# Attention on one core: the inverse sums are turned as a batch of the next job, and the split of the output weights is dealt over four exponentials

## The chip, the core and the metric

One core of a Trainium2 chip: TensorE (PE) multiplies and transposes into PSUM, VectorE (DVE), ScalarE (ACT) and GpSimd (POOL) compute, SyncE (SP) and POOL issue DMAs. The metric is the device time of one execution in microseconds, as the median of several. Engines run their own queues in order and wait on semaphores.

## The reference

One inference step of a decoder trunk of two layers, on 1024 prompt tokens and 8 x 4 sample tokens, model width 1024. Each layer mixes with four mixers (convolution A, dilated attention B, sparse attention C, gMLP D) of 256 channels each, then a SwiGLU channel mixer:

```python
def mixer_prompt(h, w_in, ...):
    (a_h, ..., b_q, b_k, b_v, c_q, c_k, c_v, c_qi, c_ki, c_wi, d_u, d_v) = split_proj(h, w_in)
    res = [dilated_prompt(qb, kb, vb, w, d) for (w, d) in DIL_PAIRS]
    out_b = merge_by_denominator([r[0] for r in res], [r[1] for r in res])
    out_c = dsa_prompt(qc, kc, vc, qi, ki, c_wi)          # softmax over 256 chosen keys
    ...
def finish(x, m, w_o, g_post_mix, g_pre_ffn, g_post_ffn, w_gate, w_up, w_down):
    x = x + rmsnorm(m @ w_o, g_post_mix)
    h = rmsnorm(x, g_pre_ffn)
    f = (jax.nn.silu(h @ w_gate) * (h @ w_up)) @ w_down
    return x + rmsnorm(f, g_post_ffn)
```

What matters here is softmax attention of the prompt in B and C (scores plus a bias or mask, exponential, division by the row's sum, times values) and the product m @ w_o that follows it.

## The kernel before

Per layer three stages run one after the other, with a barrier between: `mix_in` (projections, index scores, choice of keys), `attend` (attention of B and C, prompt and sample), `channel` (output projection and SwiGLU).

`attend` has 32 prompt jobs in order: mixer C, then B, and in each the blocks of 128 query tokens n = 7 down to 0, two head pairs p per block. Job j takes these steps:

- `score` (PE, L1619): queries times the keys of n + 1 blocks, for two heads, in pieces of up to 512 columns.
- `bias_scores` (DVE, L1879, L1884): adds mask or bias, keeps row maxima.
- `exps` (ACT, L1795): two exponentials of (n + 1) x 128 columns, with row sums.
- `invert` (DVE, L1891): reciprocal of the two sums, spread over 128 columns (`inv_rows`, in code `rep`).
- `turn` (PE, L1631): transposes the probabilities in batches of up to four 128 x 128 tiles, one batch into one bank, banks 2 and 3 in turn; `unload` (ACT, L1803) copies a batch to `probs_t`. A batch waits until the one two before it is unloaded.
- `values` (PE, L1643): values times transposed probabilities, into bank 4; then (L1646) the transposition of `inv_rows` into the other half of bank 4, which counts up `valued`.
- `keep_inverse` (ACT, L1842): copies that to `inv_cols`.
- `out` (DVE, L1897): product times `inv_cols` into `mT`.

They are skewed by hand: iteration j has the scores of job j, the values of job j - 2, the reciprocal of j - 1, the output of j - 2, the batches of j - 1 in steps of two batches, and the exponentials of j. The sample's attention (key transpositions L1660 and their copies L1811 and L1905, scores L1676, softmax L1825, transposition of its probabilities L1706 and L1708 with copies L1835 and L1939, values L1732, gathering L1744) is merged in: every step of both lists has an estimated time, the prompt's being the sum of costs times 1.9, and one list of `events`, sorted by time, is the order of all engines.

Before the last exponentials stands `split` (ACT, L1819 and L1820). The output weights w_o are multiplied in two parts, `wo_hi` (rounded) and `wo_lo` (the rest), and so is `mT` (`act_hi`, `act_lo`); `split` makes `wo_hi` and the first third of `act_hi` for row blocks 0 and 1, and POOL their `wo_lo` (L1605). SP loads the weights (L453) when the sample's output of both mixers is stored. `channel` begins with these products: eight of wo_hi[0] and act_hi (L2208), eight with act_lo (L2211, made by DVE, L2612), eight with wo_lo (L2213), then block by block with L2185, where PE waits for POOL's `wo_lo` of blocks 2 to 7 (L2563).

## Time and profile before

| | us |
|---|---|
| median of 3 runs | 3122.98 (3119.48 to 3125.42) |
| profiled execution, its own time | 3117.82 |
| its span, first to last instruction | 3116.0 |
| PE busy | 3014.4 (97%) |
| DVE, ACT, POOL busy | 1443.3, 1049.4, 734.7 |
| attention stage of the first layer | from 438 to 686 |
| granted TensorE clock, mean | 0.991 |

The profile is one execution. A timeline row gives start, length, engine, line, operation, output and inputs, shapes and count, and in brackets the idle time before it with what ended it. Rows of several instructions are merged. A matmul's end is modelled and overlaps the next one's start, so lengths on PE are better read from one start to the next.

### The profile page before, as it was taken

To read this page: it belongs to the slowest core of one execution; us is meant where nothing else is said; L and a number is where in the kernel's file an instruction comes from. 1 tells how busy PE (TensorE), PEld (TensorE's weight loads), DVE (VectorE), ACT (ScalarE), POOL (GpSimd) and SP (SyncE) were. 2 spreads that over 40 slices of the span, in tenths; PEclk is the share of its full clock that TensorE was granted. 3 is DMA by queue.
4 is the path that set the end of the run, shared out by engine and by line. 5 is a ranking of instruction groups with operands and counts; after the bars stand their busy time and mean duration, and the time that the engine had idled before them with its cause. 6 is when DMAs were issued, how large, how long until landed. Compare 5 with 4: busy or idle time off the path is not lost. (4 is left out here: it accounts for less than half of the span.)

```text
span 3116.0 us, 48843 instructions
## 1 busy us (share of the span) xinstructions
PE 3014.4 (97%) x19766; PEld 2645.1 (85%) x19766; DVE 1443.3 (46%) x3314; ACT 1049.4 (34%) x2058; POOL 734.7 (24%) x526
## 2 busy tenths in 40 slices
PE   8999999989999999999999999999999999999998
PEld 6777756669999999999966777665799999999997
DVE  5579675557611111123574887665574211111115
ACT  4266625554311111011332765355552111110112
POOL 4002031325312212143300200413352222122131
PEclk9999999999999999999999999999999999999999
DMA  6020135652211111121321111456511111111131
GB/s 191 26 63 28 56 139 176 220 200 70 71 48 48 42 47 48 48 65 52 120 77 34 54 38 51 179 173 227 178 58 60 48 41 48 48 48 42 47 117 56
DMA packets 254073, 263.55 MB, mean 85 GB/s; under 512 B 24993, under 2 KB 224570, under 8 KB 253850
## 3 DMA queue, kind: packets, MB, share of 16 engines
q1 hardware_dynamic: 233370, 189.11, 19.5%
q0 software_dynamic: 20480, 71.32, 6.6%
q8 instruction: 159, 2.61, 0.3%
q14 instruction: 64, 0.52, 0.1%
HBM read 229.73 MB, written 30.65 MB: 84 GB/s over the span
## 5 line engine op out<-in xcount | busy, mean ns | idle before, releaser
L2185 PE MATMUL ps<-act_hi,w_hi 128*128 128x352 f32 x2112 | 683.4, 324 | 5.6 <-DVE act_lo L2637 3.8
L2185 PE MATMUL ps<-act_lo,w_hi 128*128 128x352 f32 x2112 | 677.0, 321 | 0.0
L2185 PE MATMUL ps<-act_hi,w_lo 128*128 128x352 f32 x2112 | 676.7, 320 | 0.0
L2559 POOL TENSOR_TENSOR w_lo<-w_raw,w_hi 128x1024 fp32r<-128x1024 f32 x132 | 322.6, 2446 | 1023.7 <-ACT w_hi L2399 1023.6
L707 PE MATMUL ps<-w_in_slots,hT 128*128 128x256 f32 (+1 forms) x2048 | 450.9, 376 | 3.4 <-PEq L192 3.4
L707 PEld LDWEIGHTS ps<-w_in_slots,hT 128*128 128x128 f32 x2048 | 375.8, 193 | 59.7 <-issue 10.3
L2185 PEld LDWEIGHTS ps<-act_hi,w_hi 128*128 128x128 f32 x2112 | 396.2, 188 | 11.3 <-DVE act_lo L2637 5.9
L2650 DVE TENSOR_TENSOR a_raw<-ps,silu 128x352 f32<-128x352 f32 x120 | 62.9, 525 | 726.6 <-PE ps L2185 726.5
L2185 PEld LDWEIGHTS ps<-act_lo,w_hi 128*128 128x128 f32 x2112 | 396.8, 188 | 0.2
L2185 PEld LDWEIGHTS ps<-act_hi,w_lo 128*128 128x128 f32 x2112 | 396.0, 188 | 0.0
L2185 PE MATMUL ps<-a_hi,w_hi 128*128 128x352 f32 x1056 | 345.2, 327 | 0.0
L2185 PE MATMUL ps<-a_hi,w_lo 128*128 128x352 f32 x1056 | 340.0, 322 | 0.0
L2185 PE MATMUL ps<-a_lo,w_hi 128*128 128x352 f32 x1056 | 339.7, 322 | 0.0
L2399 ACT ACTIVATE w_hi<-w_raw 128x1024 fp32r<-128x1024 f32 x132 | 139.7, 1058 | 460.4 <-DMA w_raw<-in_w_down 287.7
L2447 ACT ACTIVATE silu<-ps 128x352 f32<-128x352 f32 x120 | 55.8, 465 | 675.8 <-PE ps L2185 675.8
L710 PE MATMUL ps<-hT,w_in_slots 128*128 128x352 f32 x768 | 229.7, 460 | 0.0
L1145 DVE TENSOR_SCALAR_CACHE_REDUCE mask_c<-score,sel_cand 128x1024 bf16<-128x1024 f32 x248 | 219.2, 940 | 0.5
L710 PEld LDWEIGHTS ps<-hT,w_in_slots 128*128 128x128 f32 x768 | 145.1, 190 | 80.9 <-issue 1.6
L2185 PEld LDWEIGHTS ps<-a_lo,w_hi 128*128 128x128 f32 x1056 | 199.2, 189 | 1.1
L2185 PEld LDWEIGHTS ps<-a_hi,w_hi 128*128 128x128 f32 x1056 | 198.1, 188 | 1.1
L2185 PEld LDWEIGHTS ps<-a_hi,w_lo 128*128 128x128 f32 x1056 | 198.5, 188 | 0.0
L938 ACT ACTIVATE mask_s<-xT,sel_cand 32x2080 bf16<-32x2080 f32 x62 | 125.3, 2021 | 32.6 <-DVE sel_cand L1150 32.4
(368 smaller groups left out, 4251.2 us busy)
## 6 DMA issues: line engine op xcount, KB each, us to landing
w_raw<-in_w_gate SPq DMA_DIRECT2D x44, 512.0 KB, 3.8
w_raw<-in_w_up SPq DMA_DIRECT2D x44, 512.0 KB, 3.8
w_raw<-in_w_down SPq DMA_DIRECT2D x44, 512.0 KB, 3.8
w_in_slots<-in_w_in SPq DMA_DIRECT2D x18, 1024.0 KB, 5.3
xpark<-xT SPq DMA_DIRECT2D x9, 1408.0 KB, 5.6
xT<-xpark SPq DMA_DIRECT2D x6, 1408.0 KB, 16.3
hT<-xpark SPq DMA_DIRECT2D x6, 1408.0 KB, 12.8
wo_raw<-in_w_o SPq DMA_DIRECT2D x16, 512.0 KB, 5.9
```

The source lines that it names most:

```text
L707: ins = pe.matmul(ps[:m, bank[i], 0:w], hT[:, k, cols(n)], W[:, g % 2, k, 0:w], start=(k == 0), stop=(k == KC - 1))
L710: ins = pe.matmul(ps[:, bank[i], 0:TH], W[:, g % 2, k, n * P:(n + 1) * P], hT[:, k, th * TH:(th + 1) * TH], start=(k == 0), stop=(k == KC ...
L938: act.activation(junk[x], score[x], ACT.Sign, bias=cand[:rows[x], at[x]].bitcast(F32), accum_out=count[:rows[x], at[x]]).then_inc(q["count ...
L1145: return dve.tensor_scalar(junk[x], score[x], value, None, ALU.is_ge, ALU.add, accum_out=acc)
L2185: ins = pe.matmul(bank(b), w, x, start=first and i == 0, stop=end and i == 2)
L2399: act.activation(w_hi[slot(j)][:, 0:K, :], w_raw[slot(j)][:, 0:K, :], ACT.Copy).then_inc(w_hi_done, 1)
L2447: act.activation(sg(f, th), bank(unit_bank(n)), ACT.Silu).then_inc(sg_done, 1)
L2559: pool.tensor_tensor(w_lo[slot(j)][:, 0:K, :], w_raw[slot(j)][:, 0:K, :], w_hi[slot(j)][:, 0:K, :].bitcast(F32), ALU.subtract).then_inc(w_ ...
L2650: dve.tensor_tensor(raw, bank(unit_bank(n)), sg(chunk(p_, i), th), ALU.mult).then_inc(mul, 1)
```

## The change

`inv_rows` of job j is no longer transposed at the end of `values(j)`. It becomes a batch of its own, numbered with the others ahead of the batches of job j + 1: it takes bank 2 or 3 in its turn, waits for the batch two before it and for `rep_done`, and ACT copies it to `inv_cols` in `unload`. `keep_inverse` and its semaphore go. `valued` is counted up by the last product. The steps are again of two batches, and `out` of the job before stands behind the first; the inverse has an estimated cost of 0.11 like any tile, so the merged order changes through the whole stage. `split` becomes four pieces: the two copies to `act_hi` ahead of the exponentials of jobs 28 and 29, those to `wo_hi` ahead of jobs 30 and 31. `wo_lo` of block 1 is made by POOL in `channel`.

```diff
+    batches = []
+    for j, (x, n, p) in enumerate(jobs):
+        batches += [(j - 1, None, 0, 1)] if j else []
+        batches += [(j, hh, a, min(4, n + 1 - a)) for hh in range(2) for a in range(0, n + 1, 4)]
+    batches.append((J - 1, None, 0, 1))
...
-        if j >= 2:
-            step("out", j - 2)
-        if 1 <= j <= J:
-            mine = batches_of[j - 1]
-            for e in range(0, len(mine), 2):
-                step("turn", *mine[e:e + 2], cost=0.11 * sum(batches[b][3] for b in mine[e:e + 2]))
+        mine = ([inverse_of[j - 2]] if j >= 2 else []) + (batches_of[j - 1] if 1 <= j <= J else [])
+        for e in range(0, len(mine), 2):
+            step("turn", *mine[e:e + 2], cost=0.11 * sum(batches[b][3] for b in mine[e:e + 2]))
+            if e == 0 and j >= 2:
+                step("out", j - 2)
...
-    events.insert(events.index(("exp", J - 1)), ("split",))
+    for i in range(4):
+        events.insert(events.index(("exp", J - 4 + i)), ("split", i % 2, i < 2))
...
-            for k in range(2):
-                pool.wait_ge(wo_split, k + 1)
-                pool.tensor_tensor(c.wo_lo[:, k, :], c.wo_raw[:, k, :], c.wo_hi[:, k, :].bitcast(F32), ALU.subtract)
+            pool.wait_ge(wo_split, 1)
+            pool.tensor_tensor(c.wo_lo[:, 0, :], c.wo_raw[:, 0, :], c.wo_hi[:, 0, :].bitcast(F32), ALU.subtract)
...
+                if hh is None:
+                    pe.wait_ge(rep_done, j + 1)
+                    pe.transpose(ps[:, 2 + b % 2, 0:P], rep[:, j % 2, :, :].rearrange("p h d -> p (h d)"), c.ident[:, :]).then_inc(turned, 1)
+                    return
+                pe.wait_ge(exped, 2 * j + hh + 1)
...
-                pe.wait_ge(rep_done, j + 1)
-                pe.transpose(ps[:, O_BANK, P:2 * P], rep[:, j % 2, :, :].rearrange("p h d -> p (h d)"), c.ident[:, :]).then_inc(valued, 1)
+                ins.then_inc(valued, 1)
...
+                if hh is None:
+                    if j >= 2:
+                        act.wait_ge(out_done, j - 1)
+                    act.activation(inv_cols[:, j % 2, :], ps[:, 2 + b % 2, 0:P], ACT.Copy).then_inc(unloaded, 1)
+                    return
...
-            def split():
+            def split(k, x):
                 act.wait_ge(q["pv"], NQ)
-                for k in range(2):
-                    act.wait_ge(c.wo_in[k], 16)
-                    act.activation(c.wo_hi[:, k, :], c.wo_raw[:, k, :], ACT.Copy).then_inc(wo_split, 1)
+                if x:
                     act.activation(c.act_hi[:, k, 0:TH], c.mT[:, k, 0:TH], ACT.Copy)
+                    return
+                act.wait_ge(c.wo_in[k], 16)
+                act.activation(c.wo_hi[:, k, :], c.wo_raw[:, k, :], ACT.Copy).then_inc(wo_split, 1)
...
-                    dve.wait_ge(valued, j - 1)
+                    dve.wait_ge(turned, inverse_of[j - 2] + 1)
...
-                dve.wait_ge(inv_kept, j + 1)
+                dve.wait_ge(valued, j + 1)
+                dve.wait_ge(unloaded, inverse_of[j] + 1)
...
-                if k >= 2:
-                    pe.wait_ge(wo_lo_done, k - 1)
+                pe.wait_ge(wo_lo_done, k)
...
-            for k in range(2, KC):
-                pool.wait_ge(wo_hi_done, k - 1)
+            for k in range(1, KC):
+                if k >= 2:
+                    pool.wait_ge(wo_hi_done, k - 1)
```

In the order of PE's instructions, near the end of the first layer's attention (jobs with n = 1 of mixer B; a count behind x is of instructions): before,

```order
L1643 MATMUL ps<-probs_t,v_b 64x128 x6
L1646 MATMUL ps<-ident,inv_rows 128x128
L1631 MATMUL ps<-ident,scores 128x128 x4
L1619 MATMUL ps<-xT,mT 128x128 x2
L1643 MATMUL ps<-probs_t,v_b 64x128 x4
```

and of the change, with what each waits for:

```order
L1653 MATMUL ps<-probs_t_0,v_b_0 64x128 x5
L1637 MATMUL ps<-ident,inv_rows_0 128x128 [waits at_rep_0,at_unloaded_0]
L1641 MATMUL ps<-ident,scores_0 128x128 [waits at_exped_0,at_unloaded_0]
L1641 MATMUL ps<-ident,scores_0 128x128
L1641 MATMUL ps<-ident,scores_0 128x128 [waits at_exped_0,at_unloaded_0]
L1641 MATMUL ps<-ident,scores_0 128x128
L1625 MATMUL ps<-xT,mT 128x128 [waits at_biased_0]
```

Here the inverse stands where it stood, but it now waits for an unloaded bank, and the second head's batch waits for its copy.

On ACT, at the very end of the stage, the last two jobs: before,

```order
L1803 ACTIVATE probs_t_0<-ps 128x256 [waits at_valued_0,at_turned_0] x2
L1795 ACTIVATE scores_0,row_sum_0<-scores_0,row_min_0 128x128 [waits at_rep_0,at_maxed_0]
L1795 ACTIVATE scores_0,row_sum_0<-scores_0,row_min_0 128x128
L1842 ACTIVATE inv_cols_0<-ps 128x128 [waits at_out_0,at_valued_0]
L1803 ACTIVATE probs_t_0<-ps 128x128 [waits at_valued_0,at_turned_0] x2
L1819 ACTIVATE wo_hi_63<-wo_raw_62 128x1024 [waits wo_in0,sm_pv_0]
L1820 ACTIVATE act_hi<-mT 128x352
L1819 ACTIVATE wo_hi_63<-wo_raw_62 128x1024 [waits wo_in1]
L1820 ACTIVATE act_hi<-mT 128x352
L1795 ACTIVATE scores_0,row_sum_0<-scores_0,row_min_0 128x128 [waits at_rep_0,at_maxed_0]
```

and of the change:

```order
L1817 ACTIVATE probs_t_0<-ps 128x256 [waits at_valued_0,at_turned_0] x2
L1835 ACTIVATE wo_hi_63<-wo_raw_62 128x1024 [waits wo_in0,sm_pv_0]
L1804 ACTIVATE scores_0,row_sum_0<-scores_0,row_min_0 128x128 [waits at_rep_0,at_maxed_0]
L1804 ACTIVATE scores_0,row_sum_0<-scores_0,row_min_0 128x128
L1813 ACTIVATE inv_cols_0<-ps 128x128 [waits at_out_0,at_turned_0]
L1817 ACTIVATE probs_t_0<-ps 128x128 [waits at_valued_0,at_turned_0] x2
L1835 ACTIVATE wo_hi_63<-wo_raw_62 128x1024 [waits wo_in1,sm_pv_0]
L1804 ACTIVATE scores_0,row_sum_0<-scores_0,row_min_0 128x128 [waits at_rep_0,at_maxed_0]
```

One `wo_hi` copy stands ahead of each of the last two pairs of exponentials in place of all four copies ahead of the last.

On ACT where the prompt goes over from mixer C to B and the sample's softmax of B falls (L1825, L1840 is its exponential; L1835, L1850 copy its turned probabilities): before,

```order
L1803 ACTIVATE probs_t_0<-ps 128x128 [waits at_valued_0,at_turned_0] x2
L1795 ACTIVATE scores_0,row_sum_0<-scores_0,row_min_0 128x1024 [waits at_rep_0,at_maxed_0]
L1795 ACTIVATE scores_0,row_sum_0<-scores_0,row_min_0 128x1024
L1825 ACTIVATE hT_49,sum_s_b_0<-hT_49,max_s_b_0 128x928 [waits sm_max_0]
L1835 ACTIVATE hT_49<-ps 128x512 [waits sm_qk_0,sm_p_turned_0]
L1835 ACTIVATE hT_49<-ps 128x512 [waits sm_p_turned_0]
L1835 ACTIVATE hT_49<-ps 32x128 [waits sm_p_turned_0]
```

and of the change:

```order
L1840 ACTIVATE hT_49,sum_s_b_0<-hT_49,max_s_b_0 128x928 [waits sm_max_0]
L1850 ACTIVATE hT_49<-ps 128x512 [waits sm_qk_0,sm_p_turned_0]
L1850 ACTIVATE hT_49<-ps 128x512 [waits sm_p_turned_0]
L1850 ACTIVATE hT_49<-ps 32x128 [waits sm_p_turned_0]
L1813 ACTIVATE inv_cols_0<-ps 128x128 [waits at_out_0,at_turned_0]
L1817 ACTIVATE probs_t_0<-ps 128x128 [waits at_valued_0,at_turned_0] x2
L1804 ACTIVATE scores_0,row_sum_0<-scores_0,row_min_0 128x1024 [waits at_rep_0,at_maxed_0]
```

The first two exponentials of 1024 columns stand behind the sample's copies instead of ahead of them.

## Rows read from the trace of the kernel before

**Rows 1.** The page, busy time of each engine.

```profile
PE 3014.4 (97%) x19766; PEld 2645.1 (85%) x19766; DVE 1443.3 (46%) x3314; ACT 1049.4 (34%) x2058; POOL 734.7 (24%) x526
```

**Rows 2.** By stretches: stretch and length, busy PE, PEld, DVE, ACT, POOL, clock, DMA.

```profile
600.00:650.00 50.00, 46.97 (x540) 29.58 (x536) 23.48 (x75) 25.34 (x58) 14.24 (x16) 1.00 0.84 292
650.00:686.00 36.00, 28.94 (x297) 18.72 (x293) 17.56 (x60) 21.49 (x66) 4.65 (x2) 0.90 0.27 92
```

**Rows 3.** Timeline of PE, end of the stage and first products of the next.

```profile
677.96 0.44 PE L1643 MATMUL ps<-probs_t,v_b 128*64 128x128 f32 x4 [0.57 <-ACT probs_t L1803]
...
680.92 0.86 PE L1631 MATMUL ps<-ident,scores 128*128 128x128 f32 x2 [2.26 <-ACT scores L1795]
...
685.97 2.69 PE L2208 MATMUL ps<-act_hi,wo_hi 128*128 128x352 f32 x8 [2.34 <-PEq L192]
```

**Rows 4.** Timeline of PE, an inverse ahead of transpositions.

```profile
660.10 0.33 PE L1646 MATMUL ps<-ident,inv_rows 128*128 128x128 f32 x1
660.27 1.04 PE L1631 MATMUL ps<-ident,scores 128*128 128x128 f32 x8
```

**Rows 5.** Timeline of PE, transpositions in a run, and an inverse ahead of scores.

```profile
552.76 1.04 PE L1660 MATMUL ps<-ident,ki_in 128*128 128x128 f32 x8
553.63 1.04 PE L1631 MATMUL ps<-ident,scores 128*128 128x128 f32 x8
...
601.66 0.33 PE L1646 MATMUL ps<-ident,inv_rows 128*128 128x128 f32 x1
601.92 0.92 PE L1619 MATMUL ps<-xT,mT 64*128 64x384 f32 x4
```

**Rows 6.** Timeline of PE, the four batches of a job with n = 5.

```profile
628.67 0.87 PE L1631 MATMUL ps<-ident,scores 128*128 128x128 f32 x6
630.10 0.84 PE L1631 MATMUL ps<-ident,scores 128*128 128x128 f32 x6 [0.56 <-ACT probs_t L1803]
```

**Rows 7.** Who waited for whom, 430 to 715 us: total us, times, longest.

```profile
PE ps L1631 <- ACT probs_t L1803: 6.6, 12, 0.7
```

**Rows 8.** Timeline of ACT, the copy of the inverse of rows 4.

```profile
660.47 0.28 ACT L1842 ACTIVATE inv_cols<-ps 128x128 f32<-128x128 f32 x1
```

**Rows 9.** Timeline of ACT, the end of the stage.

```profile
675.79 0.39 ACT L1795 ACTIVATE scores<-scores,row_min 128x128 f32<-128x128 f32 x1
...
677.39 0.44 ACT L1803 ACTIVATE probs_t<-ps 128x128 f32<-128x128 f32 x2
677.70 1.07 ACT L1819 ACTIVATE wo_hi<-wo_raw 128x1024 fp32r<-128x1024 f32 x1
678.65 0.51 ACT L1820 ACTIVATE act_hi<-mT 128x352 fp32r<-128x352 f32 x1
...
680.37 0.41 ACT L1795 ACTIVATE scores<-scores,row_min 128x128 f32<-128x128 f32 x1
```

**Rows 10.** Timeline of PE, transpositions of the sample's probabilities.

```profile
587.70 1.06 PE L1708 MATMUL ps<-ident,hT 128*128 128x128 f32 x8 [2.08 <-ACT hT L1835]
```

**Rows 11.** Timeline of ACT, a wide exponential and the sample's.

```profile
583.65 1.15 ACT L1795 ACTIVATE scores<-scores,row_min 128x1024 f32<-128x1024 f32 x1 [0.53 <-DVE row_min L1884]
...
585.93 1.05 ACT L1825 ACTIVATE hT<-hT,max_s_b 128x928 f32<-128x928 f32 x1
```

**Rows 12.** Timeline of SP, first load of output weights.

```profile
672.63 0.33 SPq L453 DMA_DIRECT2D wo_raw<-in_w_o  x1
```

**Rows 13.** DMA issues, 672 to 673 us: count, size, us to landing.

```profile
wo_raw<-in_w_o SPq DMA_DIRECT2D x1, 512.0 KB, 3.6
```

**Rows 14.** Groups by form, DVE, 685 to 690 and 691 to 698: busy, mean ns.

```profile
L2612 DVE TENSOR_TENSOR act_lo<-mT,act_hi 128x352 fp32r<-128x352 f32 x2 | 1.0, 522 | 1.2 <-PEq L192 1.2
...
L2612 DVE TENSOR_TENSOR act_lo<-mT,act_hi 128x352 fp32r<-128x352 f32 x3 | 7.8, 2639 | 4.8 <-ACT act_hi L2365 4.8
```

**Rows 15.** By stretches, as rows 2, around the seam.

```profile
679.00:680.00 1.00, 0.00 (x0) 0.00 (x0) 0.00 (x0) 1.00 (x3) 1.00 (x1) 0.56 0.00 0
...
689.00:690.00 1.00, 1.00 (x7) 1.00 (x7) 0.00 (x0) 0.00 (x0) 0.00 (x0) 0.82 0.99 385
```

More of the change, by code:

```diff
@@ L1407, in attend @@
     mx, nmx, sm = sb("row_max", [P, 2, 2, 2]), sb("row_min", [P, 2, 2]), sb("row_sum", [P, 2, 2])
-    in_, scored, biased, maxed, exped, turned, unloaded, rep_done, valued, inv_kept, out_done = (
-        s(f"at_{n}") for n in ("in", "scored", "biased", "maxed", "exped", "turned", "unloaded", "rep", "valued", "inv_kept", "out"))
+    in_, scored, biased, maxed, exped, turned, unloaded, rep_done, valued, out_done = (
+        s(f"at_{n}") for n in ("in", "scored", "biased", "maxed", "exped", "turned", "unloaded", "rep", "valued", "out"))
     order = "cb"
@@ L1414, in attend @@
     pieces_of = [[i for i, (jj, _, _) in enumerate(pieces) if jj == j] for j in range(J)]
-    batches = [(j, hh, a, min(4, n + 1 - a)) for j, (x, n, p) in enumerate(jobs) for hh in range(2) for a in range(0, n + 1, 4)]
-    batches_of = [[i for i, b in enumerate(batches) if b[0] == j] for j in range(J)]
+    batches = []
[3 more added lines that the diff above has]
+    batches.append((J - 1, None, 0, 1))
+    batches_of = [[i for i, b in enumerate(batches) if b[0] == j and b[1] is not None] for j in range(J)]
+    inverse_of = [i for i, b in enumerate(batches) if b[1] is None]
     O_BANK, K_BANK, S_BANK = 4, 5, 7
@@ L1572, in attend @@
     events = [e for _, e in sorted(sample + prompt, key=lambda te: te[0])]
-    events.insert(events.index(("exp", J - 1)), ("split",))
+    for i in range(4):
+        events.insert(events.index(("exp", J - 4 + i)), ("split", i % 2, i < 2))
+    assert [b for kind, *arg in events if kind == "turn" for b in arg] == list(range(len(batches)))
     assert events.index(("score", NFIRST - 1)) < min(i for i, e in enumerate(events) if e[0] == "turn")
@@ L1624, in turn @@
                 j, hh, a, nb = batches[b]
-                pe.wait_ge(exped, 2 * j + hh + 1)
                 if b >= 2:
@@ L1835, in copy_probs @@
                 act.activation(dst, src, ACT.Copy).then_inc(q["p_act"], 1)
-            def keep_inverse(j):
-                act.wait_ge(valued, j + 1)
-                if j >= 2:
-                    act.wait_ge(out_done, j - 1)
-                act.activation(inv_cols[:, j % 2, :], ps[:, O_BANK, P:2 * P], ACT.Copy).then_inc(inv_kept, 1)
             for kind, *arg in events:
@@ L1846, in _ @@
                     exps(*arg)
-                elif kind == "out":
-                    keep_inverse(*arg)
                 elif kind == "turn":
@@ L1856, in _ @@
                 elif kind == "split":
-                    split()
+                    split(*arg)
                 elif kind == "probs":
```

4 lines of the change are left out of this document (2 added, 2 removed).

## The prediction

> **What bounds the kernel now.** I read the page first: TensorE (PE) is busy 3014.4 of 3116.0 us [rows 1], so only what shortens PE's queue, or a wait in it, can shorten the program. The change lies in the attention stage (438 to 686 us in layer 0, 1978 to 2225 in layer 1) and in the seam to the channel stage. The table by stretches says that PE is not full there: 46.97 us of 50, then 28.94 of 36 [rows 2]. The timeline of PE shows what these 3 and 7 us are. In the body it is short waits of a transposition for the copy that empties its bank; at the end of the stage it is the chain exponential, transposition, copy, values, and one gap of 2.26 us behind the split of the output weights [rows 3]. Both are within reach of the change, and both layers show the same rows within 0.1 us, so I cost one layer and double it. Against a profiled execution of 3117.82 us and a median of 3122.98, everything below is in tenths.
>
> **1. The inverse's transposition moves.** Before, it stands between values and what follows. Ahead of another transposition it occupies PE for 0.17 us [rows 4], ahead of scores for 0.26 [rows 5]; amid others one takes 0.11 (eight from 552.76 to 553.63) [rows 5]. So entering a run of transpositions costs 0.06 and leaving it 0.1, and the 0.11 itself is merely moved. I counted the unbroken runs of transpositions in PE's order: 71 per layer before, 65 after. 6 x 0.16 = **-1.0 us**. VectorE's reciprocal, for which the transposition waits as before (rep_done), was issued a job earlier and is long done.
>
> **2. Jobs of four batches (n of 4 to 7).** The third batch needs the bank of the first. It starts 1.43 us after the first whatever the second's size (628.67 to 630.10) [rows 6], so PE stands 1.43 - 0.06 - 0.11 x tiles: 0.49 us at eight tiles, 0.60, 0.71, 0.82 at seven, six, five. The profile lists 12 such waits [rows 7] (6.6 us by its modelled ends; 8.4 by starts). With the inverse in front and steps of two batches, sample work falls between other pairs: from the order, nine full waits remain (6.2 us) and five short ones of 0.17 to 0.38 where the fourth batch now follows the second and third at once (1.3 us). 7.5 - 8.4 = **-1.0 us** (rounded; -0.5 if the profile's own sizes hold).
>
> **3. Jobs of two batches (n of 0 to 3) get a wait that they did not have.** Banks alternate by batch number, so now the inverse has one bank, head 0 the other, and head 1 needs the inverse's bank back. The path: transposition starts 660.10 [rows 4], ScalarE's copy starts 660.47 and lasts 0.28 [rows 8], PE goes on 0.13 after a copy's end (677.39 + 0.44 to 677.96) [rows 3, 9]. That is 0.78 us, against 0.17 + 0.11(n + 1) of work in front: PE stands 0.2, 0.3, 0.4, 0.5 us for n = 3, 2, 1, 0. Of the eight such jobs of mixer C, three have sample work between the heads and don't pay; the other five pay 1.9. Of mixer B's, the four with n of 3 and 2 pay 0.9. Queued behind the waiting transposition are PE's scores and values of the next job, and ScalarE's copy of head 1. **+2.8 us.** Bounds 1.5 (the copy's wait covered by issue gaps) to 3.5.
>
> **4. Around the sample softmax.** The sample events keep their estimated times, while every prompt job is now costed 0.11 x 1.9 longer, so sample work comes about a job earlier against the prompt by the end of the stage. Before, ScalarE runs the two 1024-wide exponentials (583.65, about 2.2 us) ahead of the sample's (585.93) and of the copies that PE awaits for 2.08 us [rows 10, 11]. In the new order both wide exponentials stand behind these copies. The 2.28 us are gone from in front of the sample's exponential (1.05), but so is what hid the finding of its maximum on VectorE: walking the new order with the old durations I get about 1.1 us of waits at these transpositions where 2.08 stood. **-0.9 us**, from -1.6 to 0.
>
> **5. The split of output weights.** Before: four activations in a row, 677.70 to 680.37, 2.67 us, ahead of the last exponential, and PE stands 2.26 for it [rows 3, 9]. Of these a wo_hi copy takes 0.95 (677.70 to 678.65), so an act_hi copy 0.38. After: one act_hi copy ahead of each of exponentials 28 and 29, one wo_hi copy ahead of 30 and 31. The loop there, exponential to exponential, takes 1.90 us (675.79 to the split's start at 677.70, where the last one would have begun) and is exactly what PE waits on, so the two 0.95 stay on the path. At most the two 0.38 are won: -0.8. In the same loop the inverse's copy now stands on ScalarE behind the exponential, and head 1's transposition waits for it: 0.2 for three jobs, +0.6. **-0.2 us**, from -1.3 (PE far enough ahead that the inverse's copy is never late) to +0.8. The weights are no new wait: they land 3.6 us after an issue at 672.63 [rows 12, 13], and the issue comes a job earlier now, while the first is wanted about 677.
>
> **6. wo_lo of row block 1 goes to the channel stage.** POOL has nothing to do there until ScalarE has split the next block, and PE wants the piece only behind its first 24 matmuls, of which eight alone take 2.69 us [rows 3]. What it meets is VectorE's act_lo: alone it lasts 0.52 us, beside POOL's subtractions 2.64 [rows 14]. The first act_lo then ends at 688.6 instead of 686.5; PE wants it when its first eight matmuls are through (685.97 + 2.69) [rows 3]: 688.66. **+0.2 us** as a margin, 0 to 0.7.
>
> By the Trainium skill (SBUF — State Buffer, "two separate sides") the pair of ports that VectorE and GpSimd share is an exclusive lock, and with two SBUF inputs on VectorE the later one is blocked for the whole instruction. The trace agrees in kind (2.64 against 0.52), and the rule speaks against this part: the first act_lo would end a whole subtraction and its own length later.
>
> **The sum:** -1.0 - 1.0 + 2.8 - 0.9 - 0.2 + 0.2 = -0.1 us a layer, -0.2 in all: **3122.8 us** beside the median of 3122.98. This kernel's measurement can tell some 0.2% from no change, 6 us; the forecast is no change. Extremes of the six terms don't come together; I take about 1.8 us a layer either way, and 2 us for the median of a few runs.
>
> **Rivals.**
> *The tail opens, faster.* If the gap of 2.26 us goes and none takes its place, PE's clock may not fall. It fell to half (1.2 GHz) inside that gap (0.56 in the stretch 679 to 680, so at about 679.1), and came back to 2.4 GHz only at about 689.4 (0.82 in 689 to 690), when PE had been full since 685.97; at half clock the first eight matmuls of the channel stage take 2.69 us instead of about 1.35 [rows 3, 15]. Then term 5 is -2.0 and the clock gives -1.4: 3.4 us a layer, 3116 us. Against it: 0.95 stays in front of both last exponentials, and the barrier leaves PE idle another 2.34 us anyway. 0.16.
> *Slower by the shared bank.* The mechanism of term 3 at its upper end in all sixteen small jobs, through the tail too (3.5 plus four times 0.4 instead of 0.2 for three, +1.0), and nothing won at the softmax (0 instead of -0.9): +2.6 a layer over the sum, 3128; it decides (over 0.2%) from 3.1 us a layer, where head 1 waits 0.6 instead of 0.4 on average. For it: PE's waits for ScalarE's copies are there already, 12 a layer [rows 7]; against: in the tail PE can turn the inverse while it waits for the exponential anyway. 0.2, of it half beyond 6 us.
> *The shared port.* If act_lo waits a whole subtraction and only then runs, it ends at 685.97 + 2.64 + 0.52 = 689.1, PE stands 0.5 us in either layer: 3123.6 us. 0.1, within no change. This is the result that the lock rule of the Trainium skill (same page and section) gives.
> *Nothing reaches PE.* The moved copies only trade places and terms 1 to 4 are absorbed by key transpositions: 3123, as the forecast. Part of its chance.
>
> **How the numbers follow.** Forecast 0.54, open tail 0.16 (about all of it faster), shared bank 0.2 (half of it slower by over 0.2%), shared port 0.1. So faster 0.16, same 0.74, slower 0.10. Range: from the open tail's 3116.5 to the shared bank's 3128, which leaves out about 1 in 10 on either side.
>
> **What would show it.** In the profile after: L1637 (inverse) with waits of L1641 on ScalarE's inv_cols of some 0.2 to 0.5 us in jobs with n under 4 (term 3); the 2.26 us gap near 680 gone and two or three gaps near 1 us at the two jobs before it (term 5); the 2.08 us wait of the sample's transpositions near 1 (term 4); wo_lo of block 1 right behind the barrier beside a first act_lo of over 2 us (term 6); clock at half from about 680 to 689 still. The forecast is wrong if PE's clock stays at full through the seam, or if head 1's waits are missing from the list.

## The result, and the profile after

| | us |
|---|---|
| before, median of 30 runs | 3119.76 (3116.52 to 3125.49) |
| after, median of 30 runs | 3124.07 (3121.91 to 3129.8) |
| ratio after to before | 1.0015, 95% interval 1.0009 to 1.0020 |
| span of the profiled execution, before and after | 3116.0, 3123.4 |

The changed kernel is slower by about 4.5 us, 0.15%: less than the 0.2% named in the prediction as telling from no change, yet outside the interval of the measurement, and not the 0.2 us gain that the sum gave. That the forecast time, 3122.8 us, lies only 1.3 us from the measured 3124.07 is luck: it was built on a median of three runs, 3122.98, which lies 3.2 us above the median of thirty. The page answers to [rows 1] with

```profile
PE 3029.6 (97%) x19766; PEld 2647.9 (85%) x19766; DVE 1450.5 (46%) x3314; ACT 1056.5 (34%) x2058; POOL 736.3 (24%) x526
```

PE's busy time is 15 us up with the same number of instructions, which is no guide to the 4.5: matmul ends are modelled, and at half clock the same products count for nearly twice (eight are listed as 2.69 us, at full clock as 1.52). So I compare the times between two fixed places in PE's order: "stage" is from PE's first scores product to its first product of the channel stage, "seam" from there to the first product of the dense loop behind the first 24 (L2185 before, L2192 after).

| layer | stage before, after | seam before, after | clock falls to half, before and after | clock is back |
|---|---|---|---|---|
| first | 247.72, 248.72 | 5.47, 6.80 | 679.1, 683.6 | 689.4, 693.9 |
| second | 246.61, 247.39 | 5.62, 6.95 | 2218.5, 2226.4 | 2228.8, 2236.7 |

Stage +1.0 and +0.8, seam +1.33 twice: 4.4 us, which is what the medians show. The other 3 us between the two spans lie in stages that the change does not touch (the first stage begins 1.14 us later, at 439.39 instead of 438.25). The clock was at half for 64.9 us of the span after and for 58.0 before, with the same 20.5 of it around the two seams; half of the 6.8 us between, 3.4, is about that 3. Such stretches come and go between profiled executions: over all kernels below, whose code is the same up to there, the first stage begins anywhere from 437.60 to 439.39.

First the stage. Who waited for whom, 430 to 715 us, after (PE's rows; total us, times, longest):

```profile
PE ps L1653 <- DVE mT L1904: 2.2, 5, 0.7
PE ps L1641 <- ACT probs_t L1817: 2.1, 7, 0.4
PE ps L1715 <- DVE hT L1946: 1.5, 1, 1.5
...
PE ps L1641 <- ACT inv_cols L1813: 1.1, 6, 0.3
PE ps L1669 <- ACT hT L1825: 1.0, 3, 0.3
PE ps L1717 <- ACT hT L1850: 0.9, 1, 0.9
PE ps L1641 <- ACT scores L1804: 0.7, 2, 0.4
```

and before, of the waits for mT:

```profile
PE ps L1643 <- DVE mT L1897: 1.1, 2, 0.7
```

The 6.6 us for probs_t of [rows 7] are 2.1, and the 2.26 us of [rows 3] are two waits for scores of 0.35. Two new rows stand in their place, the inverse's copy (inv_cols) and VectorE's copy of the sample's probabilities (hT L1946), and the waits for mT have doubled. PE's timeline in a job with n = 0 shows the first:

```profile
588.64 0.30 PE L1637 MATMUL ps<-ident,inv_rows 128*128 128x128 f32 x1
588.77 0.29 PE L1641 MATMUL ps<-ident,scores 128*128 128x128 f32 x1
589.30 0.33 PE L1641 MATMUL ps<-ident,scores 128*128 128x128 f32 x1 [0.24 <-ACT inv_cols L1813]
```

From head 0 to head 1 it takes 0.53 us where 0.11 are work: 0.42 of standing, though the bracket, which goes by a modelled end, says 0.24.

The table takes every row of PE's timeline in the second layer's stage, gives it the time from its start to the next row's (its own wait included), and sums by kind. "Big" are jobs with n of 4 to 7, "small" those with n of 0 to 3, "tail" the last four jobs.

| PE's time in the stage, second layer | before | after | difference |
|---|---|---|---|
| inverses outside the tail | 5.77 | 4.43 | -1.34 |
| values, scores outside the tail | 34.36, 43.61 | 34.92, 43.29 | +0.24 |
| transpositions, big jobs of C and B | 17.09, 17.56 | 15.69, 16.94 | -2.02 |
| transpositions, small jobs of C and B | 4.90, 3.52 | 7.00, 4.25 | +2.83 |
| sample probabilities' transpositions | 5.81 | 6.12 | +0.31 |
| key transpositions | 51.40 | 52.48 | +1.08 |
| everything in the tail | 10.08 | 10.02 | -0.06 |

In the first layer key transpositions differ by +0.37 only. By the list of waits little of either is waiting: for the gathered pages 3.4 us before and 3.9 after in the second layer (4.5 and 4.6 in the first), for ScalarE's copies of keys 0.3 and 1.0, but a wait of 0.9 for VectorE's copy of keys is gone. Most of the difference lies in the lengths of the transpositions themselves, and no run here takes it apart.

Now the seam. PE, after:

```profile
685.17 0.48 PE L1637 MATMUL ps<-ident,inv_rows 128*128 128x128 f32 x1
688.11 2.69 PE L2215 MATMUL ps<-act_hi,wo_hi 128*128 128x352 f32 x8 [2.46 <-PEq L192]
690.91 2.71 PE L2218 MATMUL ps<-act_lo,wo_hi 128*128 128x352 f32 x8
693.42 1.65 PE L2220 MATMUL ps<-act_hi,wo_lo 128*128 128x352 f32 x8
694.91 0.33 PE L2192 MATMUL ps<-act_hi,wo_hi 128*128 128x352 f32 x1
```

Before, the second group of eight began 2.48 us behind the first and the third 1.71 behind the second; now 2.80 and 2.51. VectorE and POOL at the same place:

```profile
688.11 3.17 DVE L2619 TENSOR_TENSOR act_lo<-mT,act_hi 128x352 fp32r<-128x352 f32 x2 [1.27 <-PEq L192]
```

```profile
688.10 2.38 POOL L2570 TENSOR_TENSOR wo_lo<-wo_raw,wo_hi 128x1024 fp32r<-128x1024 f32 x1 [5.64 <-POOLq L192]
```

Two act_lo in 3.17 us where they took 0.96: the first, 0.53 us before, now lasts 2.74 and ends at 690.85, 0.4 us behind POOL's end. PE stands 0.32 for it (2.80 - 2.48). The other 1.0 us is clock. By stretches (clock is the third number from the end):

```profile
683.00:684.00 1.00, 0.69 (x2) 0.28 (x2) 0.70 (x1) 0.73 (x5) 0.00 (x0) 0.81 0.00 0
693.00:694.00 1.00, 1.00 (x6) 1.00 (x5) 0.14 (x1) 1.00 (x3) 0.48 (x1) 0.57 1.04 418
```

It fell inside the tail, at 683.6, and was back at 693.9, 5.74 us into the channel stage; before it was back 3.39 us into it ([rows 15], 0.82 in 689 to 690). The stretch at half clock is 10.24 us long in both; it only lies 2.35 us later against the channel stage. PE works through that time at 1.2 instead of 2.4 GHz (eight products in 2.48 instead of 1.36 us, see before_fill), so half of the 2.35 us is lost, less half of the 0.32 in which it stood: 1.02. With the 0.32 that is the 1.33.

### The profile page after: what moved, and what is told of

Read it like the earlier page. It is cut to its first block and busy times, and to the rows that moved or that the text cites. A ratio compares the mean times of both kernels' runs of the same rounds, so it can differ in the third digit from the quotient of the medians.

```text
span 3123.4 us, 48975 instructions
## 1 busy us (share of the span) xinstructions
PE 3029.6 (97%) x19766; PEld 2647.9 (85%) x19766; DVE 1450.5 (46%) x3314; ACT 1056.5 (34%) x2058; POOL 736.3 (24%) x526
## 5 line engine op out<-in xcount | busy, mean ns | idle before, releaser
L2192 PE MATMUL ps<-act_hi,w_hi 128*128 128x352 f32 x2112 | 683.5, 324 | 5.5 <-DVE act_lo L2644 3.8
L2192 PE MATMUL ps<-act_lo,w_hi 128*128 128x352 f32 x2112 | 677.0, 321 | 0.0
L2192 PE MATMUL ps<-act_hi,w_lo 128*128 128x352 f32 x2112 | 676.7, 320 | 0.0
L2192 PEld LDWEIGHTS ps<-act_hi,w_hi 128*128 128x128 f32 x2112 | 396.1, 188 | 11.1 <-DVE act_lo L2644 5.9
L2192 PEld LDWEIGHTS ps<-act_lo,w_hi 128*128 128x128 f32 x2112 | 396.8, 188 | 0.2
L2192 PEld LDWEIGHTS ps<-act_hi,w_lo 128*128 128x128 f32 x2112 | 395.9, 187 | 0.0
L2192 PE MATMUL ps<-a_hi,w_hi 128*128 128x352 f32 x1056 | 345.2, 327 | 0.0
L2192 PE MATMUL ps<-a_hi,w_lo 128*128 128x352 f32 x1056 | 339.9, 322 | 0.0
L2192 PE MATMUL ps<-a_lo,w_hi 128*128 128x352 f32 x1056 | 339.6, 322 | 0.0
L2192 PEld LDWEIGHTS ps<-a_lo,w_hi 128*128 128x128 f32 x1056 | 199.1, 189 | 1.1
L2192 PEld LDWEIGHTS ps<-a_hi,w_hi 128*128 128x128 f32 x1056 | 198.1, 188 | 1.1
L2192 PEld LDWEIGHTS ps<-a_hi,w_lo 128*128 128x128 f32 x1056 | 198.5, 188 | 0.0
```

The costliest lines, as they stand in the source:

```text
L2192: ins = pe.matmul(bank(b), w, x, start=first and i == 0, stop=end and i == 2)
```

## The experiments

Times are medians of 11 runs (own_first_fill: 5) beside runs of the kernel before on the same chip; the ratio is to those. "Stage" and "seam" as above, both layers.

| kernel | us, before beside it | ratio, 95% interval | stage | seam | clock back, us into the channel stage |
|---|---|---|---|---|---|
| before | | | 247.7, 246.6 | 5.47, 5.62 | 3.4, 3.7 |
| after | 3124.07, 3119.76 | 1.0015 (1.0009 to 1.0020) | 248.7, 247.4 | 6.80, 6.95 | 5.7, 6.1 |
| lo_back | 3123.19, 3120.06 | 1.0009 (1.0000 to 1.0019) | 248.5, 247.3 | 6.35, 6.67 | 5.3, 6.0 |
| block_split | 3126.56, 3120.06 | 1.0020 (1.0011 to 1.0029) | 249.4, 248.7 | 6.44, 6.76 | 5.0, 5.7 |
| dealt_only | 3119.38, 3120.06 | 0.9999 (0.9990 to 1.0008) | 247.2, 246.6 | 5.25, 5.69 | 2.9, 3.9 |
| inverse_only | 3124.87, 3120.06 | 1.0017 (1.0008 to 1.0026) | 248.8, 249.9 | 6.10, 5.38 | 4.8, 3.2 |
| same_times | 3125.49, 3119.85 | 1.0015 (1.0006 to 1.0024) | 251.0, 252.9 | 5.88, 5.98 | 3.7, 4.0 |
| out_first | 3123.25, 3119.85 | 1.0009 (1.0000 to 1.0018) | 248.2, 247.4 | 6.98, 7.17 | 6.2, 6.6 |
| before_fill | 3117.20, 3119.85 | 0.9991 (0.9982 to 1.0000) | 246.8, 247.0 | 3.92, 3.92 | never half |
| after_fill | 3123.70, 3119.85 | 1.0011 (1.0002 to 1.0020) | 247.5, 247.1 | 6.78, 7.01 | 5.7, 6.4 |
| fill_gap | 3120.16, 3121.11 | 0.9995 (0.9986 to 1.0004) | 247.0, 246.3 | 5.47, 5.46 | 3.6, 4.1 |
| own_bank | 3118.57, 3121.11 | 0.9992 (0.9983 to 1.0001) | 245.5, 244.9 | 5.98, 6.03 | 4.5, 4.6 |
| dealt_first_fill | 3112.88, 3121.11 | 0.9975 (0.9966 to 0.9984) | 246.1, 245.3 | 3.92, 3.93 | never half |
| own_first_fill | 3112.12, 3121.11 | 0.9964 (0.9950 to 0.9978) | 245.7, 244.6 | 3.91, 3.94 | never half |

**wo_lo of block 1 back in the attention stage (lo_back).** The changed kernel with

```diff
-            pool.wait_ge(wo_split, 1)
-            pool.tensor_tensor(c.wo_lo[:, 0, :], c.wo_raw[:, 0, :], c.wo_hi[:, 0, :].bitcast(F32), ALU.subtract)
+            for k in range(2):
+                pool.wait_ge(wo_split, k + 1)
+                pool.tensor_tensor(c.wo_lo[:, k, :], c.wo_raw[:, k, :], c.wo_hi[:, k, :].bitcast(F32), ALU.subtract)
```

> The changed kernel with one part undone: wo_lo of row block 1 is again made by POOL in the attention stage, behind the last split. It asks what the seam's 1.33 us a layer are. By one theory (two causes): the wait of PE for the first act_lo goes (0.32 us a layer, 688.11 + 2.48 to 690.91 in the changed kernel), but the clock still comes back only near 693.8, because it fell late (683.8 instead of 679.1): 0.6 us in all below the changed kernel, seam (first L2215 to first L2192) near 6.5. By the rival (one cause): it is the stand of PE at 690.6 that held the clock down, and without it the clock is back 3.4 us after the stage begins, as before: seam 5.5 us, 2.6 us in all below the changed kernel.

PE's timeline of this kernel:

```profile
687.85 2.69 PE L2216 MATMUL ps<-act_hi,wo_hi 128*128 128x352 f32 x8 [2.46 <-PEq L192]
690.33 2.55 PE L2219 MATMUL ps<-act_lo,wo_hi 128*128 128x352 f32 x8
692.68 1.68 PE L2221 MATMUL ps<-act_hi,wo_lo 128*128 128x352 f32 x8
```

The second group is 2.48 us behind the first again, so the stand of 0.32 came from POOL's subtraction beside act_lo. The clock came back at 693.2 all the same. Seam 6.35 and 6.67 are near the 6.5 of the first theory; the rival's 5.5 is not there. The stand is one part of the seam's loss, and the smaller one. (The time is 0.9 us below the changed kernel's by medians, with intervals that overlap: the reading rests on the rows.)

**The split in one piece again (block_split).** The changed kernel with

```diff
-        events.insert(events.index(("exp", J - 4 + i)), ("split", i % 2, i < 2))
+        events.insert(events.index(("exp", J - 1)), ("split", i // 2, i % 2 == 1))
```

> The changed kernel with one part undone: the four copies of the split stand together ahead of the last exponential again; the inverse with the probabilities and wo_lo of block 1 in the channel stage stay. By the theory that the clock pays for the opened tail: a gap of about 2.3 us comes back in the tail and the clock falls there, near 680, and is back about 3.4 us after the channel stage begins, so the seam is near 5.8 us (0.32 for act_lo kept) instead of 6.8, while the tail is 0.5 to 1 us longer: total within 1 us of the changed kernel. By the rival, that the seam's loss comes from the shared port alone, the seam stays at 6.8 us and the tail's loss is added: 1 to 2 us slower than the changed kernel.

Slower than the changed kernel by 2.5 us by medians, 1.6 by the ratios (1.0020 and 1.0015), whose intervals overlap. The stage is longer by 0.7 and 1.3 us in the profile, which points to a dealt split worth some 1 us a layer once the inverse is moved. The seam is shorter by 0.36 and 0.19 only, not by 1. Neither account fits whole: the tail's loss is as the rival said, and the clock, though the gap is back, fell at 682.2 and not near 680 as the theory had it.

**The dealt split alone (dealt_only).** The kernel before with the same four insertions as the changed kernel.

> The kernel before with one part of the change: the split's four copies dealt over the last four exponentials, nothing else. By the theory: the 2.26 us gap is replaced by shorter ones, some 1 us a layer is won in the tail, the clock falls later and comes back later, 1 us a layer is lost in the first 24 matmuls of the channel stage: within 1 us of the kernel before. By the rival, that the clock has nothing to do with the split: seam unchanged at 5.5 us and 2 us faster than before in all.

PE's timeline of this kernel shows what stands where one gap of 2.26 us stood:

```profile
677.71 0.86 PE L1632 MATMUL ps<-ident,scores 128*128 128x128 f32 x2 [0.85 <-ACT scores L1796]
679.32 0.69 PE L1644 MATMUL ps<-probs_t,v_b 128*64 128x128 f32 x4 [0.75 <-DVE mT L1899]
...
681.87 0.69 PE L1644 MATMUL ps<-probs_t,v_b 128*64 128x128 f32 x4 [0.75 <-DVE mT L1899]
685.32 2.69 PE L2210 MATMUL ps<-act_hi,wo_hi 128*128 128x352 f32 x8 [2.35 <-PEq L192]
```

0.7 us faster by medians, not to be told from none; the stage is 0.5 and 0.05 us shorter, the seam as before. The gap is dealt out with the copies; both copies of wo_hi still stand ahead of exponentials that PE waits for. The clock fell 7.4 and 6.4 us ahead of the channel stage (before: 6.9 and 6.5), so my account that a dealt split makes it fall late is wrong.

**The inverse alone (inverse_only).** The changed kernel with both edits above, so only the inverse's move is left.

> The kernel before with one part of the change: the inverse turned and kept like a batch of probabilities; the split in one piece and wo_lo of block 1 in the attention stage as before. By the theory that the attention stage's loss is made ahead of the tail (waits of head 1 for the inverse's copy, and a new 1.5 us wait at the sample's probabilities in place of the 2.08 us one): the stage is 1.5 to 1.9 us longer than before, seam at 5.5 us, 3 to 4 us slower than before in all. By the rival, that the inverse's move is even and the loss belongs to split and seam: within 1 us of before.

4.8 us slower by medians: the whole loss of the change, so the rival is out. The stage is longer by 1.1 and 3.3 us. (In the second layer the clock was also at half from 2143.2 to 2146.6, up to 1.7 of its 3.3.) The seam did not stay at 5.5 as expected: it is 6.10 in the first layer, with the clock's fall 5.4 us ahead of the channel stage instead of 6.9, and 5.38 in the second. So the clock can fall later with the moved inverse alone, without the dealt split and without act_lo's wait.

**The planner's old times (same_times).**

```diff
-            step("turn", *mine[e:e + 2], cost=0.11 * sum(batches[b][3] for b in mine[e:e + 2]))
+            step("turn", *mine[e:e + 2], cost=0.11 * sum(batches[b][3] for b in mine[e:e + 2] if batches[b][1] is not None))
```

> The changed kernel, but the planner counts no cost for an inverse's transposition, as before, so the sample attention's events keep their old places against the prompt's. It asks whether the 1.65 us a layer that the kernels with the moved inverse lose ahead of the tail come from the new merge of the two rows of events (term 4 of the prediction, which promised a gain) or from the banks and copies themselves (terms 2 and 3). By the theory of the merge: the stage up to the fourth values from the end comes back from 237.0 to about 236, 2 us in all below the changed kernel. By the theory of the banks: within 1 us of the changed kernel, with the waits for inv_cols still there.

1.4 us above the changed kernel by medians, same ratio: the 2 us that the theory of the merge promised are not there, though the interval does not exclude them. The waits for inv_cols are there (four, 0.8 us), and the small jobs of C take 7.1 us as in the changed kernel, not 4.9: their loss is not the merge's. The big jobs of C take 17.6 and 17.1 us, no less than before (16.9 and 17.1) and not 16.0 and 15.7 as in the changed kernel, so in mixer C the gain in four-batch jobs does hang on the merge. Around the softmax nothing comes back: one wait of 2.1 and one of 0.5 us stand where the changed kernel has 0.9, 0.2 and 1.5. (The transpositions there took 6.56 and 6.94 us instead of 6.12, but part of that is clock.) The stage in this one profile is longer mostly because the clock also fell in its middle, right behind the wait of 2.1 (590.9 to 594.3, 2133.7 to 2143.9); the kernel before has the same wait there and kept its clock, which no run here explains.

**VectorE multiplies before it inverts (out_first).** In the loop over steps of the changed kernel:

```diff
-        if 1 <= j <= J:
-            step("rep", j - 1)
...
                 step("out", j - 2)
+                if j <= J:
+                    step("rep", j - 1)
```

> The changed kernel with VectorE's reciprocal of a job moved behind the multiplication (out) of the job before it instead of ahead of it. It asks who holds up the values: the trace shows 10 waits of the values for mT, 4.4 us, in the changed kernel, and VectorE doing a reciprocal of 0.95 us right ahead of the mT. By the theory that the reciprocal's place costs them: these waits go to under 1.5 us, and 2 to 3 us are won in all. By the rival, that the wait is that for ScalarE's copy of the inverse (the multiplication now needs it a bank later): the waits stay, within 1 us of the changed kernel.

The waits of the values for mT fell from 2.2 us a layer to 0.4, and a wait of 0.7 for ScalarE's copies took half of their place. The stage is 0.5 and 0.0 us shorter, the time 0.8 us by medians, 1.9 by the ratios, whose intervals overlap; 2 to 3 were expected. The reciprocal did hold up the multiplication, but with it out of the way PE waited for ScalarE's copies and exponentials instead.

**The clock kept up, kernel before (before_fill).** On PE, 20 unused transpositions ahead of the last job's head 0, 6 ahead of the last values, and 10 behind the last inverse (the first of the three is shown):

```diff
+            def fill(n):
+                for _ in range(n):
+                    pe.transpose(ps[:, 6, 0:P], c.ident[:, :], c.ident[:, :])
...
+                if (j, hh) == (J - 1, 0):
+                    fill(20)
```

> The kernel before with 36 transpositions of the identity into an unused bank added on PE at the end of the attention stage: 20 in the 2.26 us gap, 6 in the 0.75 us one, 10 behind the last inverse. They compute nothing that is used. It measures what the clock costs at the seam. By the theory that the half clock is the price of the idle tail: the clock stays full or falls later than 679, the first 24 matmuls of the channel stage take 3.9 us instead of 5.5 and the last transpositions 0.4 instead of 0.86, 2 us a layer, 4 us in all faster than before. By the rival, that the clock falls anyway in the barrier's 2.3 us: it falls near 685 and comes back near 695, the 24 matmuls take 7 us or more, and the kernel is 2 to 3 us slower than before.

```profile
683.54 1.25 PE L1625 MATMUL ps<-ident 128*128 128x128 f32 x10
686.04 1.52 PE L2219 MATMUL ps<-act_hi,wo_hi 128*128 128x352 f32 x8 [1.25 <-PEq L192]
687.40 1.44 PE L2222 MATMUL ps<-act_lo,wo_hi 128*128 128x352 f32 x8
688.68 1.44 PE L2224 MATMUL ps<-act_hi,wo_lo 128*128 128x352 f32 x8
```

The seam is 3.92 us in both layers: 1.55 and 1.70 won by 36 products that compute nothing. The rival, a clock that falls in the barrier anyway, is ruled out for a barrier of 1.25 us behind work. The whole is 2.65 us faster by medians, with an interval that reaches 1, and less than the 4 expected. The stage is 0.9 us shorter in one layer and 0.4 longer in the other: the seam carries nearly all of the gain.

**The clock kept up, changed kernel (after_fill).** The same helper, 3 behind each of the inverses of the jobs third and second from last, 6 ahead of each of the last two values, 10 behind the last inverse: 28 in all (the expectation's 31 is a miscount; the trace has 28).

> The changed kernel with 31 such unused transpositions of the identity on PE in the last three jobs of the attention stage: 3 behind each of two inverses, 6 ahead of each of two values, 10 behind the last inverse (and 3 more at the third from the end). By the first theory: clock full through the seam, 24 matmuls in 4.2 us instead of 6.8, 5 us in all below the changed kernel. By the rival: the clock falls in the barrier, near 687, comes back later than 693.8, and the seam is 7.5 us or longer: 1 to 2 us above the changed kernel.

```profile
685.06 1.52 PE L2224 MATMUL ps<-act_hi,wo_hi 128*128 128x352 f32 x8 [1.37 <-PEq L192]
687.85 2.71 PE L2227 MATMUL ps<-act_lo,wo_hi 128*128 128x352 f32 x8 [1.28 <-DVE act_lo L2628]
690.37 1.63 PE L2229 MATMUL ps<-act_hi,wo_lo 128*128 128x352 f32 x8
```

Neither theory. The clock was full over the barrier, PE was through its first eight in 1.4 us and then stood for act_lo, 1.28 us by the bracket and 1.45 from start to start (2.80 where before_fill has 1.35); POOL's subtraction of 2.38 us held act_lo up. The clock fell there, at 687.4, and the seam is 6.78 and 7.01. So the price of the moved wo_lo depends on the clock: 0.32 us when PE runs at half and comes late itself, 1.45 and a fallen clock when it runs at full.

**Only the gap filled (fill_gap).** The kernel before with `fill(20)` in the gap and no other.

> The kernel before with 20 unused transpositions of the identity on PE in the 2.26 us gap ahead of the last exponential's transpositions, and none elsewhere. It asks whether the seam's price follows the place at which the clock falls. By the theory: nothing in the chain of waits changes, the clock falls later than 679.1 (near 684, in the barrier) and comes back that much later (near 694 instead of 689.4), so the first 24 matmuls of the channel stage take 7 us or more instead of 5.5, and the kernel is 2 to 3 us slower than before although no engine waits longer. By the rival, that only idle time sets the clock's cost and less of it is better: the seam stays at 5.5 or falls, and the kernel is equal to before or up to 2 us faster.

```profile
685.00:686.00 1.00, 0.15 (x1) 0.18 (x2) 0.15 (x1) 0.00 (x0) 0.00 (x0) 1.00 0.00 0
686.00:687.00 1.00, 1.00 (x4) 1.00 (x5) 0.81 (x2) 0.00 (x0) 0.00 (x0) 0.50 0.42 37
...
689.00:690.00 1.00, 1.00 (x6) 1.00 (x6) 0.00 (x0) 0.58 (x1) 0.00 (x0) 0.80 1.01 414
```

The theory's time did not come: the clock fell late, at 686.0 and 2225.4, as it said, but was back after 3.4 us, not 10, so the seam stayed at 5.47. A late fall alone is not dear. What differs from the changed kernel is how long it stays at half: there 10.2 us, of which 5.7 lie in dense work. The time, 0.9995, can't be told from the kernel before.

**The inverse with its own bank (own_bank).** lo_back with

```diff
-                    pe.transpose(ps[:, 2 + b % 2, 0:P], rep[:, j % 2, :, :].rearrange("p h d -> p (h d)"), c.ident[:, :]).then_inc(turned, 1)
+                    pe.transpose(ps[:, O_BANK, P:2 * P], rep[:, j % 2, :, :].rearrange("p h d -> p (h d)"), c.ident[:, :]).then_inc(turned, 1)
...
+                e = heads.index(b)
+                if e >= 2:
+                    pe.wait_ge(unloaded, heads[e - 2] + 1)
-                    ins = pe.transpose(ps[:, 2 + b % 2, t * P:(t + 1) * P], S[:, j % 2, hh, (a + t) * P:(a + t + 1) * P], c.ident[:, :])
+                    ins = pe.transpose(ps[:, 2 + e % 2, t * P:(t + 1) * P], S[:, j % 2, hh, (a + t) * P:(a + t + 1) * P], c.ident[:, :])
```

and the same in ScalarE's copies; heads is the list of the batches that are no inverses.

> The changed kernel with wo_lo of block 1 back in the attention stage, and the inverse turned at the new place but into the second quarter of the values' bank, as before, so the batches of probabilities alternate their two banks among themselves. Against the run without the bank change (lo_back): by the theory that the shared bank costs 2.8 us a layer in jobs of two batches (transpositions of those jobs 4.90 to 7.01 us in mixer C, 3.52 to 4.24 in B) these go back to 4.9 and 3.5, no wait of head 1 for inv_cols is left, the gains on the inverse's own entries (1.36 a layer) and most of that in four-batch jobs stay: 4 to 5 us below lo_back, 1 to 2 us below before. By the rival, that the copies of ScalarE, later by the inverse's, set the pace whatever the bank: within 1.5 us of lo_back.

The waits of PE, 430 to 715 us, of this kernel:

```profile
PE ps L1644 <- ACT probs_t L1820: 5.0, 11, 0.7
...
PE ps L1656 <- DVE mT L1907: 2.8, 5, 0.9
...
PE ps L1718 <- DVE hT L1949: 1.5, 1, 1.5
```

No wait for inv_cols is left. Against lo_back, by the table of PE's time, the small jobs went from 7.0 to 5.1 us (C) and 4.25 to 3.4 (B), the big ones from 15.7 and 17.05 to 16.1 and 17.4, the inverses stayed at 4.3. The stage is 3.0 and 2.4 us shorter and the ratio 0.0017 lower, 5.3 us; the two intervals do no more than touch. The shared bank is what made the moved inverse dear: without it the stage is 2.2 and 1.7 us shorter than before, and the kernel 2.5 us faster than before by medians, with an interval that just reaches 1.

**All that helped, on the kernel before (dealt_first_fill).** Split dealt, multiplication before reciprocal, and `fill` of 7, 3 and 10 in the tail.

> The kernel before with three edits: the split dealt over four exponentials, VectorE's reciprocal behind the multiplication of the job before, and 30 unused transpositions of the identity in the tail (7 ahead of head 0 of each of the last two jobs, 3 ahead of each of the last two values, 10 behind the last inverse). By the theory: clock full through the seam (24 matmuls in 3.9 us), the tail 1 us a layer shorter than before: 5 to 6 us faster than before. By the rival, that the wait for ScalarE's two wo_hi copies takes all that the multiplication gives: as the kernel before with filled gaps, 2.7 us faster.

8.2 us faster than before by medians, interval 0.9966 to 0.9984; more than the 5 to 6 expected. Seam 3.92; stage 1.6 and 1.3 us shorter: 6.1 us of it are at these places, the rest is not placed. The three edits were not taken apart here.

**And on own_bank (own_first_fill).**

> The kernel own_bank with the reciprocal behind the multiplication and the same 30 unused transpositions in the tail. By the theory that the two causes add up (bank and clock): 6 to 8 us faster than before, the fastest of all. By the rival, that the softmax's wait (1.5 us for VectorE's copy of the sample's probabilities, behind two reductions of scores) and the longer tail eat the bank's gain: equal to the kernel with dealt split and filled tail.

```profile
681.88 1.25 PE L1634 MATMUL ps<-ident 128*128 128x128 f32 x10
684.50 1.52 PE L2230 MATMUL ps<-act_hi,wo_hi 128*128 128x352 f32 x8 [1.37 <-PEq L192]
```

The lowest ratio of all, 0.9964 (0.9950 to 0.9978). But its median is only 0.8 us under dealt_first_fill's, and the intervals overlap: the two kernels can't be told apart, as the rival said. The likely reason, not tested, is that own_bank's gain against the kernel before comes partly from the same tail.

## Why the prediction was wrong

The sum was 2.3 us a layer too low (-0.1 forecast, +2.2 measured). Two of its steps failed: step 4, the gain around the sample softmax, and the clock at the seam, which had no price in the sum. All steps, a layer each, against the table of PE's time, stage and seam:

1. **The inverse's transposition moved: -1.0, measured -1.1.** The inverses' own time fell by 1.34, of which values and scores give 0.24 back, in part as a wait for mT.
2. **Four-batch jobs: -1.0, measured -2.0** in the second layer, -1.5 in the first (16.90 + 17.58 to 15.95 + 17.04). In dealt_only, which has these jobs as before, they took 34.1 and 34.2 us instead of 34.5 and 34.7, so up to 0.4 of it may be chance. Right in sign and on the small side: by the brackets no wait of 0.7 is left, the longest is 0.4.
3. **Two-batch jobs: +2.8, measured +2.83.** C +2.10 where 1.9 was said, B +0.73 where 0.9 was. The stands of 0.33 us at n = 1 and 0.42 at n = 0 are near the 0.4 and 0.5 of the text. own_bank takes the cause away and 2.7 us go.
4. **Around the sample softmax: -0.9, measured +0.31.** The first half came as forecast: 2.08 fell to 0.87. What I left out stands a group later:

```profile
587.11 1.16 PE L1717 MATMUL ps<-ident,hT 128*128 128x128 f32 x8 [0.87 <-ACT hT L1850]
...
595.77 1.13 PE L1625 MATMUL ps<-xT,mT 64*128 64x512 f32 x4
596.84 0.98 PE L1717 MATMUL ps<-ident,hT 128*128 128x128 f32 x7
599.33 0.27 PE L1715 MATMUL ps<-ident,hT 128*32 128x128 f32 x1 [1.51 <-DVE hT L1946]
```

and on VectorE

```profile
596.95 0.75 DVE L1885 CUSTOM_DVE_ANT_0 scores<-ps,bias_b,row_max 128x512 f32<-128x512 f32 x1 [4.90 <-PE ps L1625]
...
597.63 0.74 DVE L1885 CUSTOM_DVE_ANT_0 scores<-ps,bias_b,row_max 128x512 f32<-128x512 f32 x1
...
598.50 0.68 DVE L1946 COPY hT<-ps 128x512 f32<-128x512 f32 x1
```

In the new order a scores product stands just ahead of the probabilities' second group, so VectorE has two reductions of 0.75 us to do before the copy that PE's next transposition waits for. I walked ScalarE's and PE's new order there, and VectorE's only up to the maximum. This is the first step that failed, by 1.2 us a layer. It is read from these rows, which both layers have; no run takes this wait away.

5. **Tail and split: -0.2, measured -0.06 by PE's rows**, up to -0.4 with the barrier. The two copies of wo_hi stayed on the path, as said. The gap of 2.26 is gone, as said; what came is not two or three gaps near 1 us but six of 0.15 to 0.73, 2.4 us in all. "The tail opens", my rival for faster, did not happen in the changed kernel. That a tail without idle time is worth as much as it said is shown by before_fill: seam 3.92 instead of 5.5.
6. **wo_lo of block 1 at the seam: +0.2 (0 to 0.7), measured +0.32.** The act_lo took 2.74 us, near the 2.64 of the row. The error was in where PE wants it: I took the modelled length of the first eight products (2.69) instead of start to start, 2.48. The rival of the shared port has a wrong term: its 2.64 is the length of VectorE's own instruction beside POOL's, and POOL's is 2.38, so "a whole subtraction and its own length" is 2.38 + 0.52 = 2.90 and not 3.16. Measured is 2.74: act_lo ended 0.4 us behind POOL's subtraction. In the kernel before, a later act_lo that starts 0.34 us behind POOL's (691.72 and 691.38) lasts 2.45 and also ends 0.4 behind it. The rule of the Trainium skill (SBUF — State Buffer, "two separate sides"), that the later of the two is blocked for the whole instruction, fits both. It was right to speak against this part, and at full clock the part costs 1.45 (after_fill).

**What no step held** is the clock. The prediction said "clock at half from about 680 to 689 still" and gave it no price in the forecast; it fell at 683.6 and came back at 693.9, and at 2226.4 and 2236.7 in the second layer: +1.0 us a layer, the second thing that failed and nearly half of the error. I had treated the clock as something that could only get better. That the price is real is shown by before_fill, where a full clock takes 1.55 and 1.70 us off the seam, and that it is not act_lo's stand by lo_back. Per layer the miss of 2.3 us is 1.2 (step 4), 1.0 (clock), 0.4 to 1.1 (key transpositions, not in the sum), 0.1 (step 6), less what step 2 and the rest of the stage gave beyond the forecast.

Of the rivals, "slower by the shared bank" is, in its mechanism, what inverse_only and own_bank show, but at the size that the forecast itself already held (2.8). A rival that only stretched a price already in the sum could not catch the two costs that no part of it held.

**Open.** Why the clock falls nearer to the channel stage in the kernels with the inverse in a shared bank is not settled: 6.9 and 6.5 us ahead of it before, 7.4 and 6.4 in dealt_only, 5.7 and 5.6 in own_bank, 5.4 down to 3.6 in after, lo_back, block_split, inverse_only and out_first. But same_times, with the shared bank, has 6.5 and 2.9. One profiled execution of each does not tell a cause from chance; that the two layers of before agree within 0.4 us, and those of after too, speaks for a cause, and inverse_only and same_times, whose layers differ by 1.8 and 3.7, against it. So of the change's 4.5 us, 2 hang on a clock whose fall I can place but not explain.

## What to carry to other kernels

When a buffer's user is added to a pair that alternates, count the batches of the shortest job: a third user makes the second one wait for a copy that was never in its way, and here that cost 2.8 us a layer, more than either gain of the same move (1.1, and 1.5 to 2.0). When an order is changed, walk every engine's new order as far as the next stage, not only up to the wait that one wants to remove. And price the clock at both ends of a seam: a few products that compute nothing, put where PE waits anyway, took 1.6 us a layer off the seam (2.7 us in all by medians, at the edge of the interval), and some 8 us together with two small moves.

## What the runs showed of the hardware

- PE's clock stayed at 2.4 GHz over the idle barrier (1.25 us) when transpositions of a constant filled the waits before it, and the 24 products behind it took 3.92 us instead of 5.2 to 7.2.
- How long the clock stays at half differs: it fell at 679.1 with an idle tail behind it and was back after 10.2 us; it fell at 686.0 with dense work behind it and was back after 3.4.
- One subtraction on VectorE, alone 0.52 us, lasts 2.74 us when GpSimd starts its own of 2.38 us at the same moment, and 2.45 when it starts 0.34 us later: it ends 0.4 us behind GpSimd's either way. PE notices 0.32 us of it at half clock and 1.45 at full.
